# Sums of y's squares made on GpSimd for seven of eight units, and attn_out's operand written behind the last unit of attn_in

## The diff under test

In all four stages that make y, GpSimd adds the squares of units 0 to 6 in `t4` (six adds of 128x512 or 128x544), and TensorE makes four sums behind the last unit: the two tiles of `t4` and the two of the last unit's squares. ScalarE squares the third ffn part's y by one instruction a unit instead of two, and waits for GpSimd's add before it writes a buffer of `sq` again. Fourteen of attn_out's 16 operand tiles are written behind the eighths of attn_in's last unit; the last two after it. Counters are renumbered to fit.

```diff
+def pe_y_sums(k, turn, n):
+    pe = k.pe
+    pe.wait_ge(k["root_made"], 2 * turn + 1)
+    for j in range(4):
+        if j < 2:
+            pe.wait_ge(k["y_added"], 6 * turn + 6)
+        else:
+            pe.wait_ge(k["y_squared"], 8 * turn + 8)
+        m = pe.e.matmul(k.b(6, n), k.C("ones"), (k.t4 if j < 2 else k.sq)[:, j, 0:n], start=j == 0, stop=j == 3,
+                        skip_group_check=True)
+    m.then_inc(k["y_summed"], 1)
...
 def pe_to_y(k, u0, n, stage, turn, before=None):
-    def squares(c):
-        pe.wait_ge(k["y_squared"], 8 * turn + c + 1)
-        for j in range(2):
-            m = pe.e.matmul(k.b(6, n), k.C("ones"), k.sq[:, 2 * (c % 2) + j, 0:n], start=c == 0 and j == 0,
-                            stop=c == 7 and j == 1, skip_group_check=True)
-        m.then_inc(k["y_summed"], 1)
-
...
         pe_unit(k, u0 + c, out, n, stage=stage, shared=n == S)
-        if c:
-            squares(c - 1)
-    squares(7)
+    pe_y_sums(k, turn, n)
...
-        if q == 4 and c:
-            sums(c - 1)
-    sums(7)
+    pe_y_sums(k, 1, S)
...
-    pe_to_y(k, k.unit["attn_out"], T2, 4, 1)
+    pe_to_y(k, k.unit["attn_out"], T2, 4, 2, "attn_in_evicted")
...
+    steps += [(185 + q, lambda q: act_high2(k, q), (q,)) for q in range(7)]
...
+def act_high2(k, q):
+    act = k.act
+    act.wait_ge(k["outs_gated"], q + 1)
+    act.wait_ge(k["eighth_multiplied"], 8 * k.unit["attn_out"] - 7 + q)
+    for kt in (2 * q, 2 * q + 1):
+        act.e.activation(k.ah[:, kt, :], k.proj2[:, kt, :], ACT.Copy).then_inc(k["operand_high"], 1)
...
 def act_attn_out(k):
-    act = k.act
-    for kt in range(KT):
-        act.wait_ge(k["outs_gated"], kt // 2 + 1)
-        act.e.activation(k.ah[:, kt, :], k.proj2[:, kt, :], ACT.Copy).then_inc(k["operand_high"], 1)
-    act_to_y(k, k.unit["attn_out"], k.y2, T2, 1)
+    act_high2(k, 7)
+    act_to_y(k, k.unit["attn_out"], k.y2, T2, 2)
...
+def dve_low2(k, q):
     dve = k.dve
+    dve.wait_ge(k["outs_gated"], q + 1)
+    for kt in (2 * q, 2 * q + 1):
+        dve.wait_ge(k["operand_high"], 64 + kt + 1)
+        m = dve.e.tensor_tensor(k.al[:, kt, :], k.proj2[:, kt, :], k.ah[:, kt, :].bitcast(F32), ALU.subtract)
+    m.then_inc(k["operand_made"], 1)
...
+    steps += [(186 + q, lambda q: dve_low2(k, q), (q,)) for q in range(7)]
...
+def pool_y_squares(k, turn, n):
+    pool, acc, of = k.pool, k.t4[:, 0:2, 0:n], lambda c: k.sq[:, 2 * (c % 2):2 * (c % 2) + 2, 0:n]
+    for c in range(1, 7):
+        pool.wait_ge(k["y_squared"], 8 * turn + c + 1)
+        pool.wait_ge(k["y_added"], 6 * turn + c - 1) if c >= 2 else None
+        pool.e.tensor_tensor(acc, of(0) if c == 1 else acc, of(c), ALU.add).then_inc(k["y_added"], 1)
```

More of the change, by code:

```diff
@@ L723, in pe_merge @@
                         lambda j, i: q == 3 and i == 1)
+def pe_y_sums(k, turn, n):
[9 more added lines that the diff above has]
+    m.then_inc(k["y_summed"], 1)
 def pe_to_y(k, u0, n, stage, turn, before=None):
     pe = k.pe
-    pe.wait_ge(k["root_made"], (1, 5, 7)[turn])
-    def squares(c):
-        pe.wait_ge(k["y_squared"], 8 * turn + c + 1)
-        for j in range(2):
-            m = pe.e.matmul(k.b(6, n), k.C("ones"), k.sq[:, 2 * (c % 2) + j, 0:n], start=c == 0 and j == 0,
-                            stop=c == 7 and j == 1, skip_group_check=True)
-        m.then_inc(k["y_summed"], 1)
     for c in range(8):
@@ L778, in pe_feed_forward @@
     u0 = k.unit["ffn_out2"]
[L780 to L783, removed]
     for e in range(48):
@@ L1015, in pe_program @@
     pe_feed_forward(k)
-    pe_first_unit(k, "attn_in", 3, 48)
+    pe_first_unit(k, "attn_in", 3, 32)
     pe_project(k, "attn_in", 3)
-    pe_to_y(k, k.unit["attn_out"], T2, 4, 1)
-    pe_first_unit(k, "gla_in", 5, 64, True)
+    pe_to_y(k, k.unit["attn_out"], T2, 4, 2, "attn_in_evicted")
+    pe_first_unit(k, "gla_in", 5, 48, True)
     pe_project(k, "gla_in", 5)
-    pe_to_y(k, k.unit["gla_out"], T2, 6, 2, "gla_in_evicted")
+    pe_to_y(k, k.unit["gla_out"], T2, 6, 3, "gla_in_evicted")
     pe_finish(k)
@@ L1280, in act_to_y @@
         if c >= 2:
-            act.wait_ge(k["y_summed"], 8 * turn + c - 1)
+            act.wait_ge(k["y_added"], 6 * turn + max(1, c - 2))
         act.e.activation(k.sq[:, b:b + 2, 0:n], src, ACT.Square).then_inc(k["y_squared"], 1)
     act_ahead(k)
-    act.wait_ge(k["y_summed"], 8 * turn + 8)
+    act.wait_ge(k["y_summed"], turn + 1)
 def act_residual(k, i0, x0, n, gain=None, u=None):
@@ L1336, in act_feed_forward @@
     act_ahead(k)
-    act.wait_ge(k["squares_summed"], 48)
+    act.wait_ge(k["y_summed"], 2)
     act_root(k, k.rs, S)
 def act_squares(k, c):
-    for i in (2 * c, 2 * c + 1):
-        k.act.wait_ge(k["third_evicted"], c + 1)
-        act_square(k, 32 + i, k.y1[:, i, 0:S])
+    act, b = k.act, 2 * (c % 2)
+    act.wait_ge(k["third_evicted"], c + 1)
+    if c >= 2:
+        act.wait_ge(k["y_added"], 6 + max(1, c - 2))
+    act.e.activation(k.sq[:, b:b + 2, 0:S], k.y1[:, 2 * c:2 * c + 2, 0:S], ACT.Square).then_inc(k["y_squared"], 1)
 def act_attn_in(k):
@@ L1559, in act_program @@
     act_feed_forward(k)
-    act_residual(k, 48, 16, T2, gain(96), k.unit["attn_in"])
+    act_residual(k, 32, 16, T2, gain(96), k.unit["attn_in"])
     act_attn_in(k)
     act_attn_out(k)
-    act_residual(k, 64, 32, T2, gain(112), k.unit["gla_in"])
+    act_residual(k, 48, 32, T2, gain(112), k.unit["gla_in"])
     act_gla_in(k)
@@ L1566, in act_program @@
     act_high3(k, 7)
-    act_to_y(k, k.unit["gla_out"], k.y2, T2, 2)
+    act_to_y(k, k.unit["gla_out"], k.y2, T2, 3)
     act_finish(k)
@@ L1695, in dve_operand @@
         low(kt)
-def dve_low(k, stage, src, n):
+def dve_low2(k, q):
     dve = k.dve
[L1701 to L1705, removed]
+    dve.wait_ge(k["outs_gated"], q + 1)
[3 more added lines that the diff above has]
+    m.then_inc(k["operand_made"], 1)
 def dve_w_in(k):
@@ L2135, in dve_up @@
     dve.wait_ge(k["low_rank_made"], 1)
-    dve.wait_ge(k["squares_summed"], 80)
+    dve.wait_ge(k["squares_summed"], 64)
     dve.e.tensor_tensor(k.lr[:, :], k.b(5, p=48), k.rs2[0:48, :], ALU.mult).then_inc(k["lr_made"], 1)
@@ L2292, in dve_program @@
     dve_attn_in(k)
-    dve_low(k, 4, k.proj2, T2)
+    dve_low2(k, 7)
     dve_to_y(k, k.unit["attn_out"])
@@ L2462, in pool_program @@
     run(pool_hgrn(k))
+    pool_y_squares(k, 0, S)
     pool_residual(k, S, 0)
+    pool_y_squares(k, 1, S)
     pool_residual(k, S, 16)
     pool_attention2(k)
+    pool_y_squares(k, 2, T2)
     pool_residual(k, T2, 32)
-    pool.wait_ge(k["squares_made"], 80)
+    pool.wait_ge(k["squares_made"], 64)
     pool.after(pool.step(pool.e.memset(k.rs[:, :], 1.0)))
@@ L2470, in pool_program @@
     pool_gla(k)
+    pool_y_squares(k, 3, T2)
     pool_residual(k, S, 48)
```

## The program it belongs to

```python
# first block
y = merged @ w_out[l]                                   # w_out
x = x + gate1 * rmsnorm(y, g_post_mix[l])
y = (jax.nn.silu(g_ffn) * u_ffn) @ w_ffn_out[l]         # ffn_out
x = x + gate2 * rmsnorm(y, g_post_ffn[l])
# second block, twice: attention_mixer, gla_mixer
y = (o * jax.nn.silu(gate)) @ w_out                     # attn_out, gla_out
h = h + rmsnorm_2(y, post_norm[i])
# rmsnorm(y, gain) = y * rsqrt(mean(y*y, axis=-1) + eps) * gain
```

## The kernel as it stood

| what | value |
|---|---|
| median of 3 runs (lowest to highest) | 2659.49 us (2658.64 to 2664.61) |
| the profiled execution's own time / its span | 2666.95 us / 2665.6 us |
| busy share of the span: TensorE matmul / VectorE / ScalarE / GpSimd | 94% / 66% / 50% / 8% |
| chain that ended last, by engine: TensorE / VectorE / ScalarE | 80% / 9% / 5% |
| mean granted clock of TensorE over the span | 0.972 |
| w_out stage, 742 to 827 us: PE busy, DMA share, GB/s | 85.00 of 85.00 us, 0.85, 268 |
| start of the product before a pair of sums, of that pair's first record, and of the second product behind it, w_out (256 columns) | 751.96, 752.08, 753.06 us |
| the same in ffn_out's last third (256 columns) | 1550.64, 1550.76, 1551.86 us |
| a GpSimd add of 128x272, median of 8 | 994 ns |
| a ScalarE square of 128x544, median | 618 ns |

### Its profile

One profiled execution on the slowest core, in us unless ns is written; L12 is line 12 of the kernel. 1 busy time (PEld: TensorE's weight loads), 2 busy tenths in 40 slices (PEclk: granted clock), 3 DMA queues, 4 the chain that ended last, 5 costly groups with the idle time before them and its releaser, 6 DMA issues.

```text
span 2665.6 us, 42877 instructions
## 1 busy us (share of the span) xinstructions
PE 2502.3 (94%) x17791; PEld 2304.8 (86%) x17791; DVE 1748.7 (66%) x2828; ACT 1338.7 (50%) x2377; POOL 225.5 (8%) x243
## 2 busy tenths in 40 slices
PE   3779999999997999999999998999999999999997
PEld 2679998999996888888888887998888979899997
DVE  6868676777877776577666657665655476566554
ACT  2335646654544554455545545555564446444453
POOL 0001120100002000000000002111100020211002
PEclk7889999999998999999999999999999999999998
DMA  9966666669983886688666653433334525344452
GB/s 314 378 223 195 201 195 193 200 225 301 294 283 112 232 242 204 187 235 231 180 191 189 190 176 115 136 127 111 113 126 142 162 91 159 111 127 127 143 159 79
DMA packets 506592, 493.16 MB, mean 185 GB/s; under 512 B 15063, under 2 KB 480366, under 8 KB 506126
## 3 DMA queue, kind: packets, MB, share of 16 engines
q1 hardware_dynamic: 506398, 490.42, 59.1%
HBM read 488.28 MB, written 2.10 MB: 184 GB/s over the span
## 4 chain that ended last, share of the span: by engine, by line
PE 80%; DVE 9%; ACT 5%; DMA 3%; issue 2%; POOL 1%; SPq 0%; DVEq 0%; ACTq 0%
PE bank L469 18%; PE bank L452 15%; PE bank L454 14%; PE bank L453 14%; PE bank L471 9%; DMA araw<-in_w_ada_dram 2%; DVE acc L1608 2%; DVE wl L1578 2%; ACT wh L1034 1%; PE bank L877 1%; PE bank L978 1%; POOL X L2308 1%; PE bank L851 1%; PE bank L645 1%; PE bank L735 1%
## 5 line engine op out<-in xcount | busy, mean ns | idle before, releaser
L1578 DVE TENSOR_TENSOR wl<-wraw,wh 128x512 fp32r<-128x512 f32 x1464 | 1025.1, 705 | 844.9 <-ACT wh L1034 842.4
L1034 ACT ACTIVATE wh<-wraw 128x512 fp32r<-128x512 f32 x1464 | 918.2, 630 | 1202.0 <-PE bank L454 799.8
L452 PE MATMUL bank<-ah,wh 128*128 128x272 f32 (+1 forms) x3488 | 1037.9, 298 | 29.6 <-DVE wl L1578 13.9
L454 PE MATMUL bank<-ah,wl 128*128 128x272 f32 (+1 forms) x3488 | 1003.3, 288 | 0.0
L453 PE MATMUL bank<-al,wh 128*128 128x272 f32 (+1 forms) x3488 | 999.8, 287 | 0.0
L452 PEld LDWEIGHTS bank<-ah,wh 128*128 128x128 f32 x3488 | 665.1, 191 | 67.2 <-DVE wl L1578 24.9
L453 PEld LDWEIGHTS bank<-al,wh 128*128 128x128 f32 x3488 | 664.5, 191 | 4.1 <-issue 1.2
L454 PEld LDWEIGHTS bank<-ah,wl 128*128 128x128 f32 x3488 | 664.2, 190 | 0.0
L469 PE MATMUL bank<-pair,wh 128*128 128x512 f32 x1408 | 495.2, 396 | 9.3 <-DVE pair L1683 4.9
L471 PE MATMUL bank<-pair,wl 128*128 128x256 f32 x1408 | 395.7, 281 | 0.0
L469 PEld LDWEIGHTS bank<-pair,wh 128*128 128x128 f32 x1408 | 265.5, 189 | 71.2 <-DVE pair L1683 10.0
(11 more groups left out here) (343 smaller groups left out, 2185.0 us busy)
## 6 DMA issues: line engine op xcount, KB each, us to landing
araw<-in_w_ada_dram SPq DMA_DIRECT2D x192, 512.0 KB, 5.3
wraw<-in_w_ffn_in_dram SPq DMA_DIRECT2D x176, 512.0 KB, 5.3
wraw<-in_w_in_dram SPq DMA_DIRECT2D x74, 1024.0 KB, 6.2
wraw<-in_attn_w_in_dram SPq DMA_DIRECT2D x48, 1024.0 KB, 5.2
wraw<-in_gla_w_in_dram SPq DMA_DIRECT2D x48, 1024.0 KB, 5.4
wraw<-in_w_ffn_out_dram SPq DMA_DIRECT2D x40, 1024.0 KB, 5.4
wraw<-in_w_out_dram SPq DMA_DIRECT2D x16, 1024.0 KB, 7.4
wraw<-in_attn_w_out_dram SPq DMA_DIRECT2D x16, 1024.0 KB, 5.3
```

What stands on the lines that cost most here:

```text
L452: pe.e.matmul(out(j), wh, ah(kt), start=first(j, i), stop=False, skip_group_check=True)
L454: m = pe.e.matmul(out(j), wl, ah(kt), start=False, stop=last(j, i), skip_group_check=True)
L1034: act.e.activation(k.wh[:, s % RING, :], src, ACT.Copy).then_inc(k["high_made"], 1)
L1578: dve.e.tensor_tensor(k.wl[:, r, :], src, k.wh[:, r, :].bitcast(F32), ALU.subtract).then_inc(k["low_made"], 1)
```

## Expected

The prediction took TensorE to bound the stages that make y; 22 us from sums leaving its stream and 5.9 us from the gap before attn_out made 28 us, giving 2632 us, range 2626 to 2643 us.

## Measured

The edit saved 1.1% of the run time.

The changed kernel took 2630.8 us (median of 4 runs, 2624.97 to 2634.4), the kernel before in the same comparison 2660.05 us (4 runs, 2658.64 to 2664.61). The ratio is 0.9885, 95% interval 0.9863 to 0.9907: 25 to 36 us less. The profiled execution took 2631.13 us, its span is 2629.5 us.

What follows compares the result with a forecast made beforehand.

Steps and rivals of the forecast that it cites:

- The main cause: In the stages that make y, TensorE sets the pace, so sums taken out of its stream shorten the kernel: 22 us.
- The size of a pair: In TensorE's stream, a pair of sums delays the products behind it by 0.91 us, at 256 columns by 0.87 us.
- The number of pairs that count: Six pairs leave the stream in w_out, attn_out and gla_out, seven in ffn_out: 13 x 0.87 + 12 x 0.91 = 22 us.
- gave nothing back: In w_out, some of the gain may be lost, since it already draws 268 GB/s; no size given.
- the pair that ends the chain: At the end of each y stage, one pair stays, with the same copy and square ahead of it.
- GpSimd's adds: In the y stages, adds of about 2 us each on GpSimd fit into units of over 10 us.
- The strongest way to a slower kernel: GpSimd's 24 adds hold up VectorE's splits, uncovered by the ring of four: 48 us lost against 28, 2680 us; slower 0.02.
- The boundary before attn_out: Ahead of attn_out, a 4.34 us TensorE gap plus 1.5 us from half clock: 5.9 us, expected nearly whole.
- 32 us of full work ahead of gla_out: The boundary before gla_out, already built with the early operand, shows TensorE busy 32.00 of 32 us.
- the two shares of the 5.9 us: Before attn_out: 4.34 us of TensorE standing, and 1.5 us more from some 15 products at half clock.
- The sum: Over the whole kernel, the sums' 22 us and the boundary's 5.9 us give 28 us, 2631.5 us.

## Review

### Why the prediction was right

**The main cause.** It was said that TensorE sets the pace in the four stages that make y, and that pairs of float32 sums taken out of its stream are saved whole. That is what happened: with the sums alone changed the kernel took 2637.8 us against 2660.0 us, 22.2 us less; with the same matmuls put back on constant data, waiting for nothing, it took 2655.0 us against the changed kernel's 2630.8. What the two have in common is TensorE's own time in its stream, since the matmuls put back wait for no square.

**The size of a pair.** 0.91 us at 272 columns and 0.87 at 256 were read from the distance between products around a pair, not from the records' durations, which overlap. Six pairs in attn_out make 5.46 us by that, and from its first to its last y copy the stage went from 90.04 to 84.56 us, 5.48 us less. A busy TensorE with 103.00 of 103 us in the window could be trusted here since the products' spacing was even as well.

**The number of pairs that count.** It was said that the seventh pair had already been hidden behind ScalarE's eviction in three stages, so that six count there and seven in ffn_out. The gains by stage are 5.5 us in w_out and 5.5 in gla_out (5.2 and 5.5 foretold) and 5.4 us in ffn_out (6.1 foretold). w_out gave nothing back, though the DMA queues now moved 279 instead of 268 GB/s there. Only ffn_out fell short, by 0.7 us. It was said that the pair that ends the chain stays, with the same copy and square ahead of it; in ffn_out the square is not the same. One square of 0.63 us stands there for two of 0.40, so the pair starts 0.2 us later behind VectorE's last y. And the pair now runs at half clock: in the kernel before it took 1.13 us after 3.21 us of standing, in the changed one 2.07 us after 2.56 us. Timelines and windows of the kernel before, then of the changed one; `rs` is the root that waits for the pair:

```profile
1612.00 1.13 PE L440 MATMUL bank<-sq,cs 128*128 128x256 f32 x4 [3.21 <-ACT sq L1051]
1612.27 1.28 ACT L1056 ACT_TABLE_LOAD   x1
1613.67 0.46 ACT L1061 ACTIVATE rs<-bank,cs 128x256 f32<-128x256 f32 x1
...
1612.00:1613.40 1.40, 1.13 (x4) 0.68 (x4) 0.00 (x0) 1.38 (x2) 0.00 (x0) 1.00 1.00 345
```

```profile
1593.99 2.07 PE L735 MATMUL bank<-sq,cs 128*128 128x256 f32 x4 [2.56 <-ACT sq L1342]
1596.10 0.47 ACT L1057 ACTIVATE rs<-bank,cs 128x256 f32<-128x256 f32 x1 [0.65 <-PE bank L735]
...
1594.00:1596.00 2.00, 2.00 (x4) 1.16 (x4) 0.00 (x0) 1.45 (x2) 0.00 (x0) 0.50 1.07 372
```

The granted clock is 1.00 in the one and 0.50 in the other, which is 0.94 us for that pair. Half of it is hidden: in the kernel before the root waited for a table load of ScalarE's that runs beside the pair (1.28 us) and started 1.67 us after the pair, in the changed one it waits for the pair and starts 2.11 us after it, 0.4 us later. With the pairs put back on constant data the pair stood for the same 2.56 us and took 1.25 us, so the length of the standing alone doesn't decide; why the clock fell there stays open.

**GpSimd's adds.** The prediction sized them at about 2 us each, as twice another add, and took them as hidden. Where nothing held them they take 1.29 us (128x512) or 1.36 us (128x544). All 24 met a split of a weight eighth on VectorE, and the split ended 0.55 us after the add each time. Two adds came up while VectorE ran an instruction that adds up `acc` and took 2.03 us. Engine POOL is GpSimd, DVE is VectorE, in the timeline of the changed kernel:

```profile
760.80 1.29 POOL L2323 TENSOR_TENSOR t<-t,sq 128x512 f32<-128x512 f32 x1 [9.25 <-ACT sq L1278]
761.28 1.37 DVE L1583 TENSOR_TENSOR wl<-wraw,wh 128x512 fp32r<-128x512 f32 x1 [0.80 <-ACT wh L1030]
...
749.12 1.28 DVE L1613 SCALAR_TENSOR_TENSOR acc<-araw,vec,acc 128x1024 f32<-128x1024 f32 x1
749.52 2.03 POOL L2323 TENSOR_TENSOR t<-sq 128x512 f32<-128x512 f32 x1 [214.43 <-ACT sq L1278]
```

The strongest way to a slower kernel was that the adds hold VectorE for their whole length and that this reaches TensorE, 48 us in all (2680 us). The holds are real, but VectorE was busy for only 14 us more in all, and they don't reach TensorE: with 20 of the 24 adds cut to 8 tokens a tile the kernel took 2634.0 us, and none of the four stages got shorter. In attn_out TensorE was busy for 83.00 of 83 us beside them and VectorE for 42.37, so its idle half takes them up.

**The boundary before attn_out.** The gap of 4.34 us and 1.5 us of half clock behind it, 5.9 us, were foretold as nearly all saved. With the operand alone changed the kernel took 2653.1 us, 6.9 us less, and from attn_in's last eviction to attn_out's first y copy 11.27 instead of 17.43 us passed. In the changed kernel that eviction itself starts about 0.7 us later behind the last attn_in heads, presumably since VectorE now has operand parts to write ahead of it, so some 5.5 us are left: the 5.9 less a wait of 0.39 us for a split eighth. The prediction expected no such wait, from 32 us of full work ahead of gla_out, but that stretch ends at 2537 us, before gla_out begins. The kernel before has the same wait there, behind it:

```profile
2544.79 0.36 PE L452 MATMUL bank<-ah,wh 128*128 128x272 f32 x1 [0.39 <-DVE wl L1578]
```

With the operand alone changed, and with the pairs put back, the eviction starts 2.3 us later; 1.6 us of that lie some 120 us ahead of the boundary, where in these two traces the granted clock was 0.57 for 4 us, for a reason that stays open. Filling the gap with eight idle matmuls, operand late, took back 1.5 us of the boundary and kept the clock at 1.00, so the two shares of the 5.9 us were told apart rightly.

**The sum.** 28 us were foretold. The touched stretches show 28.0 us, or 27.3 with the late eviction counted, and the medians 29.2 us, 25 to 36 us by the interval. What is beyond lies within the scatter of stretches that no part of the change touches, so that the median comes within 1 us of the 2631.5 us foretold is in part luck.

### What to carry to other kernels

On an engine whose stream is full, price an instruction by the distance between its neighbours with and without it, and count only those that stand where the engine would otherwise have worked; a neighbour that runs while the engine waits anyway is worth nothing. Work that shrinks a partition sum (adding up tiles before the matmul with ones) pays if an idle engine can do it and its holds on others fit into their slack. A gap costs more than its length when the clock falls behind it, so a stage's operand is best written behind the eighths of the stage before.

### What the runs showed of the hardware

An elementwise add on GpSimd and an instruction of VectorE's that reads two SBUF tiles ran side by side for a small part only; the later one waited. A split (one tile less another) that started 0.48 us into an add of 1.29 us took 1.37 us instead of 0.69 and ended 0.55 us after the add. An add that came up 0.41 us into a VectorE instruction of 1.28 us (`acc` from `araw` and `acc`) took 2.03 us. The Trainium skill, GPSIMD Engine Reference, section Specifications, says that GpSimd's SBUF interfaces are shared with VectorE, with contention where VectorE's instruction has two SBUF inputs; the trace agrees, with those numbers.

TensorE's clock can fall after the work has begun again. In the kernel with the sums alone changed it stood for 4.34 us, ran its first products at full clock, spaced 0.13 us from the second to the fourth, and fell to half about 0.7 us into the stage; in the kernel before the stage began at half clock, 0.62 in its first window. The Trainium skill, TensorE: Matmul & The Clock Gate, section HAM oscillation — how this bites in real kernels, says that a matmul stream that stands between bursts starts the next one at the lower clock; the kernel before agrees, the one with the sums alone changed began at the higher, and with the gap filled by 3.83 us of idle matmuls the clock stayed at 1.00. The length of the standing alone didn't decide it: in ffn_out the clock was 1.00 behind 3.21 us in the kernel before and 0.50 behind 2.56 us in the changed one.
